# Opening of a three-block transformer kernel re-ordered, and one layer's modulation products moved by a chunk

### What does this kernel compute?

```python
def adaln(cvec, w, b):
    m = jax.nn.silu(cvec) @ w + b
    return jnp.split(m, 3, axis=-1)
...
        shift, scale, gate = adaln(c, ada_w[i], ada_b[i])
        cshift, cscale, cgate = adaln(c_ctx, ada_w[i], ada_b[i])
        h = rms_norm(x, pre_g[i]) * (1.0 + scale) + shift
        hc = rms_norm(xc, pre_g[i]) * (1.0 + cscale) + cshift
...
    def project(t):          # t is h, then hc
        p = t @ w_in
        q, k, v, z = jnp.split(p, ...)
```

### Which lines change?

First weights: load 0 is cut into strips 0-1 and strips 2-3, the context moves between them, and the second part comes after modulation(1). In chunk 0 TensorE computes the 256 x tokens' strips ahead of the context's, one k at a time; ScalarE and VectorE interleave their rounding accordingly. The four "ada1" chunks stand after "in0" chunks 1 to 4 in place of 0 to 3, in the computation and in the order of the loads; the transposition of their result goes from unit (4, 1) to (5, 1).

```diff
-BESIDE_IN0 = {(c, 3): ("ada1", c) for c in range(4)}
-COLUMNS_IN0 = (4, 1)
+BESIDE_IN0 = {(c + 1, 3): ("ada1", c) for c in range(4)}
+COLUMNS_IN0 = (5, 1)
...
+            first = half_src(*loads[0])[0]
             modulation(0)
-            stream(0)
+            sp.dma_start(raw_view(0)[:, 0:2, :], first[:, 0:2, :]).then_inc(s_firstin, 16)
             for t in range(XT):
                 load(xs[:, XT + t, :], a["ctx"][0, t * P:(t + 1) * P, :], s_ctxin)
             modulation(1)
+            sp.dma_start(raw_view(0)[:, 2:4, :], first[:, 2:4, :]).then_inc(landed[0], 16)
             modulation(2)
...
-                if loads[n] == ("ada1", 1, 0):
+                if loads[n] == ("ada1", 0, 0):
...
+            X, CONTEXT = range(XT), range(XT, NT)
+            first_units(X, (0, 1))
             ada_half("ada0", 1, 0)
             stay_awake(5, 4)
+            norm0_part(0, 1)
+            ada_half("ada0", 1, 1)
+            norm0_part(1, 1)
+            mod_columns(0, 1)
+            first_units(CONTEXT, (0, 1))
+            first_units(X, (2,))
+            ada_half("ada0", 2, 0)
+            first_units(X, (3,))
+            ada_half("ada0", 2, 1)
+            for s in range(2):
+                norm0_part(2, s)
+            mod_columns(0, 2)
+            first_units(CONTEXT, (2, 3))
...
             first_hi(0, 0)
-            round_block(0, 2)
-            round_block(0, 3)
             act.wait_ge(s_ctxin, 16 * XT)
             norm0_square(2)
             norm0_square(3)
             first_hi(0, 1)
             move(mod_rows(0, 1), ("ada0", 1, 0), n=P)
+            round_block(0, 2)
             first_hi(1, 0)
+            round_block(0, 3)
             first_hi(1, 1)
```

More of the change, by code:

```diff
@@ L203, in banks_plan @@
                 gemm_unit("in0", c, t)
-            if (c, t) == (0, 3):
+            if (c, t) == (1, 3):
                 put(("ada1", 3, 0), 6)
@@ L450, in block_kernel @@
         s_gatein = sem("first_gate_chunk_in")
+        s_firstin = sem("first_weight_blocks_in")
         N_CIN, N_VEC, N_LATE = 3, 4, 10
@@ L660, in _ @@
             modulation(3)
-            for n in range(2, RAW):
-                stream(n)
-            for n in range(RAW, len(loads)):
-                if loads[n] == ("ada1", 1, 0):
+            for n in range(2, len(loads)):
+                if loads[n] == ("ada1", 0, 0):
                     b, at = place[("ada0", 1, 0)]
@@ L1032, in _, with first_units @@
             stay_awake(1, 6)
-            for t in range(XT):
-                gemm_unit("in0", 0, t, ks=range(0, 2))
+            def first_units(tiles, ks):
+                for k in ks:
+                    for t in tiles:
+                        gemm_unit("in0", 0, t, ks=[k])
+            X, CONTEXT = range(XT), range(XT, NT)
+            first_units(X, (0, 1))
             ada_half("ada0", 1, 0)
             stay_awake(5, 4)
[L1037 to L1054, removed]
+            norm0_part(0, 1)
[11 more added lines that the diff above has]
+            first_units(CONTEXT, (2, 3))
+            ada_half("ada0", 3, 0)
+            first_units(X, (4, 5))
+            ada_half("ada0", 3, 1)
+            for s in range(2):
+                norm0_part(3, s)
+            mod_columns(0, 3)
+            first_units(CONTEXT, (4, 5))
+            first_units(X, (6, 7))
             def scores0(p):
@@ L1469, in round_block @@
                 g, at = h, load_no[halves[h]]
-                act.wait_ge(landed[at % RAW], landed_at[at])
+                if h == 0 and kk < 2:
+                    act.wait_ge(s_firstin, 16)
+                else:
+                    act.wait_ge(landed[at % RAW], landed_at[at])
                 hi, weights = (part[:, kk * COLS:(kk + 1) * COLS] for part in split_parts(g)[0][0:2])
@@ L1569, in unit0 @@
                     round_context(n)
-                if (c, t) == (HALF_KT, 0):
+                if (c, t) == (HALF_KT + 1, 0):
                     move(mod_rows(1, HALF_KT - 1), ("ada1", HALF_KT - 1, 0))
@@ L2172, in first_sums, with first_lo @@
                                                   op0=ALU.add, op1=ALU.mult).then_inc(s_mod, 1), s_mod)
-            def first_lo(n, s):
-                name = ("norm0", s, n)
+            def first_lo(n, s, block):
+                name, k = ("norm0", s, n), 2 * n + block
                 tokens = tile_cols(XT * s, XT)
-                dve.wait_ge(*seq.last)
[L2178 to L2188, removed]
+                if block:
+                    dve.wait_ge(s_hi0, feature0_no(s, k) + 1)
+                    seq.freed(dve.tensor_scalar(sc[:, 4 + k % 4, tokens], psum[:, place[name][0], tile_cols(XT, XT)],
+                                                mod[:, 0, 0, k, s:s + 1], mod[:, 0, 1, k, s:s + 1], ALU.mult, ALU.add)
+                              .then_inc(bank_free(name), 1), name)
+                else:
+                    dve.wait_ge(s_f0, 2 * n + s + 1)
+                dve.wait_ge(*seq.last)
+                seq.note(dve.tensor_tensor(act_lo[:, k, tokens], sc[:, 4 + k % 4, tokens], act_hi[:, k, tokens].bitcast(F32),
+                                           ALU.subtract).then_inc(s_lo0, 1), s_lo0)
             def split_block(h, kk):
@@ L2202, in split_block, with first_los @@
                     done_halves[0] += 1
+            def first_los(n):
+                for part in range(2):
+                    for block in range(2):
+                        first_lo(n, part, block)
             first_sums(0)
             split_block(0, 0)
+            first_lo(0, 0, 0)
             split_block(0, 1)
-            first_lo(0, 0)
+            first_lo(0, 0, 1)
+            norm_in("norm0", range(XT, NT))
+            for block in range(2):
+                first_lo(0, 1, block)
+            first_sums(1)
             split_block(0, 2)
+            first_lo(1, 0, 0)
+            first_lo(1, 0, 1)
             split_block(0, 3)
[L2210 to L2214, removed]
+            for block in range(2):
+                first_lo(1, 1, block)
             first_sums(2)
@@ L2217, in _ @@
             split_block(1, 1)
-            first_lo(2, 0)
-            first_lo(2, 1)
+            first_los(2)
             split_block(1, 2)
@@ L2222, in _ @@
             first_sums(3)
-            first_lo(3, 0)
-            first_lo(3, 1)
+            first_los(3)
             split_through(2)
```

### Where does the old version spend its time?

One profiled execution on the slowest core, in us unless ns is written; L12 is line 12 of the kernel. 1 busy time (PEld: TensorE's weight loads), 2 busy tenths in 40 slices (PEclk: granted clock), 3 DMA queues, 4 the chain that ended last, 5 costly groups with the idle time before them and its releaser, 6 DMA issues.

```text
span 776.8 us, 11220 instructions
## 1 busy us (share of the span) xinstructions
PE 765.9 (99%) x4137; PEld 614.1 (79%) x4137; DVE 550.8 (71%) x985; ACT 392.8 (51%) x749; POOL 42.0 (5%) x55
## 2 busy tenths in 40 slices
PE   8999999999999999999999999999999999999998
PEld 6668777887777788867788888787788888888886
DVE  3455998987677867599757766998977554554553
ACT  4462223338788765556656656634444444434341
POOL 0120000000001010111100002200100000000000
PEclk9999999999999999999999999999999999999999
DMA  9995555333000085149221054963325845665611
GB/s 326 360 381 186 212 217 189 113 122 118 2 1 1 1 327 209 60 162 349 70 94 58 9 183 166 376 203 107 109 66 178 271 163 165 206 209 181 205 63 55
DMA packets 72409, 125.78 MB, mean 162 GB/s; under 512 B 2842, under 2 KB 36844, under 8 KB 71204
## 3 DMA queue, kind: packets, MB, share of 16 engines
q1 hardware_dynamic: 71504, 123.00, 45.8%
q10 hardware_dynamic: 388, 1.08, 0.4%
q0 software_dynamic: 464, 0.98, 0.4%
HBM read 123.99 MB, written 1.06 MB: 161 GB/s over the span
## 4 chain that ended last, share of the span: by engine, by line
PE 83%; DVE 8%; ACT 3%; DMA 3%; issue 2%; SPq 0%; POOL 0%; DVEq 0%; ACTq 0%
PE psum L871 18%; PE psum L873 17%; PE psum L872 16%; PE psum L1067 3%; PE psum L1092 3%; DMA raw<-in_a_w_in 3%; PE psum L993 3%; PE psum L1387 3%; PE psum L1388 3%; PE psum L1386 3%; PE psum L860 2%; PE psum L1165 2%; PE psum L861 2%; PE psum L862 2%; DVE w_lo L2004 2%
## 5 line engine op out<-in xcount | busy, mean ns | idle before, releaser
L872 PE MATMUL psum<-w_lo,act_hi 128*128 128x512 f32 (+1 forms) x624 | 242.0, 388 | 0.0
L871 PE MATMUL psum<-w_hi,act_hi 128*128 128x512 f32 (+1 forms) x584 | 237.5, 407 | 2.6 <-DVE act_lo L2187 2.4
L873 PE MATMUL psum<-w_hi,act_lo 128*128 128x512 f32 (+1 forms) x584 | 227.0, 389 | 0.0
L2004 DVE TENSOR_TENSOR w_lo<-raw,w_hi 128x2048 fp32r<-128x2048 f32 (+1 forms) x68 | 153.2, 2261 | 62.1 <-ACT w_hi L1425 62.1
L1425 ACT ACTIVATE w_hi<-raw 128x2048 fp32r<-128x2048 f32 (+1 forms) x72 | 136.3, 1896 | 65.5 <-PE psum L873 30.9
L871 PEld LDWEIGHTS psum<-w_hi,act_hi 128*128 128x128 f32 x584 | 109.7, 188 | 37.2 <-issue 13.3
L872 PEld LDWEIGHTS psum<-w_lo,act_hi 128*128 128x128 f32 x624 | 117.5, 188 | 20.5 <-issue 0.5
L873 PEld LDWEIGHTS psum<-w_hi,act_lo 128*128 128x128 f32 x584 | 109.6, 188 | 23.4
L1973 POOL TENSOR_TENSOR rstd<-ms,half_neg 128x1 f32<-128x1 f32 (+3 forms) x38 | 35.5, 936 | 520.6 <-DVE ms L2045 520.5
L860 PE MATMUL psum<-act_hi,w_hi 128*128 128x512 f32 x128 | 50.6, 395 | 0.5 <-DVE w_lo L2004 0.5
L861 PE MATMUL psum<-act_lo,w_hi 128*128 128x512 f32 x128 | 50.0, 390 | 0.0
(11 more groups left out here) (295 smaller groups left out, 1124.7 us busy)
## 6 DMA issues: line engine op xcount, KB each, us to landing
raw<-in_a_w_in SPq DMA_DIRECT2D x16, 1024.0 KB, 9.3
raw<-in_ada_w SPq DMA_DIRECT2D x14, 1024.0 KB, 5.2
raw<-in_w_out SPq DMA_DIRECT2D x12, 1024.0 KB, 5.5
raw<-in_w_gate SPq DMA_DIRECT2D x22, 512.0 KB, 4.1
raw<-in_w_up SPq DMA_DIRECT2D x22, 512.0 KB, 5.2
raw<-in_w_down SPq DMA_DIRECT2D x11, 1024.0 KB, 4.9
raw<-in_b_w_in SPq DMA_DIRECT2D x10, 1024.0 KB, 7.6
raw<-in_w_in SPq DMA_DIRECT2D x10, 1024.0 KB, 6.1
```

Source lines behind the costliest of these rows:

```text
L871: pe.matmul(oh, x_hi, hi, start=(k == 0), stop=False)
L872: pe.matmul(o[:, 0:n], x_hi, lo, start=False, stop=False)
L873: mm = pe.matmul(oh, x_lo, hi, start=False, stop=(k == KT - 1))
L2004: ins = dve.tensor_tensor(rest, weights, hi.bitcast(F32), ALU.subtract)
```

### How fast was the old version?

| | before |
|---|---|
| time, median of 3 runs | 779.05 us |
| the profiled execution | 778.93 us, its span 776.8 us |
| PE (TensorE matmul) busy | 765.9 us, 99% |
| DVE (VectorE) busy | 550.8 us, 71% |
| ACT (ScalarE) busy | 392.8 us, 51% |
| granted TensorE clock, all 40 slices | 9 tenths or more |
| DMA, 8 to 62 us | 354 to 400 GB/s, 128 to 174 us: 155 to 165 GB/s |
| 1 MB loads of out-projection weights, issue to landing, median | 5.5 us |
| a split of half a chunk, mean | ACT 1.90 us, then DVE 2.26 us |
| a 128x512 matmul, start to start | 0.23 us |

### Did it help?

The edit cost 1.8% of the run time.

The changed kernel takes 792.65 us (median of 5 runs, 792.24 to 794.1), beside 779.05 us before (778.64 to 779.8, 5 runs): ratio 1.0178, 95% interval 1.0167 to 1.019. It is slower by 13.6 us. The span of the profiled execution went from 776.8 to 790.5 us.

The account below looks back on a forecast made before the run. TensorE was taken to set the pace (99% busy). Waits of 5 and 9 us at chunk 5, less 3 us from the opening, gave 11 us slower, a little less at attention's start: 789.5 us, range 785.5 to 793.5.

Parts of the forecast that it names:

- its mechanism: Between chunks 4 and 5: load 20, chunk 5's first half, waits for load 14, chunk 4's own; 11 us slower in all.
- the gain of the opening: Chunk 0: smaller first weight strips and x strips filling waits end it about 3 us sooner.
- Where the second wait comes from: Chunk 5's second half: VectorE stands still through chunk 4, then needs about 12 us between splits; TensorE waits about 9 us.
- Sizes of the waits: TensorE at chunk 5: about 5 us for the first half of the weights, about 9 us for the second.
- chunk 0 ends sooner, so all behind it does: After chunk 0: its end about 3 us sooner counted in full, as -3 in the sum.
- the case that I gave as the other side: Chunk 5's weights in time, VectorE having slack, and the opening's 3 us stay: 776 us; chance of faster 6%.
- a small allowance: At attention's start: a little less than 11 us slower where that start had waited for VectorE anyway; no size given.

### Why was the prediction right, and what it missed?

The prediction was 789.5 us, 785.5 to 793.5, slower at 91%; measured were 792.65 us, against 779.05 before. It was right in its mechanism, left out the clock, and booked the gain of the opening for a reason that does not hold by itself.

**The main cause.** The change put four loads (the second layer's modulation and the gate sums' weights) between chunk 4's and chunk 5's projection weights. Before, there were two (the gate sums'). The weights go through a ring of six buffers, and a load waits for the use of the load six before it. So chunk 5's first half now waits for the buffer of chunk 4's own first half and is issued at 143.35 us, 2.6 us before chunk 4 ends, where it had been issued at 128.49, at chunk 4's beginning. With the gate sums' two loads moved behind chunk 5's weights, and nothing else but the sums that use them, the kernel took 776.17 us, 16.5 us less than the change and 0.35% under the kernel before. With the modulation moved and the old opening kept it took 796.02 us.

**Where the second wait comes from, right.** The weights have to be split into a rounded part (ScalarE) and the rest (VectorE). I said that both engines ask for that half already after the first of chunk 4's four units, unit (4, 0), and stand still, and that VectorE then has about 12 us of work before it can split chunk 5's second half. The trace shows 17.16 us of idle VectorE in chunk 4 and 12.07 us between the splits. With the two engines asking only after the last unit, (4, 3), the kernel took 783.55 us and of the two waits at chunk 5 only the first was left.

**Sizes of the waits, right in their sum.** Said: landing 5.5 us after the issue, ready 7 us after the chunk's end, TensorE's waits 5 us for the first half and 9 us for the second. Measured: landing after 5.50 us, ready 7.1 us after the chunk's end (153.10, less 145.97), waits of 5.36 and 7.23 us. The second is shorter because nine of the 12 products ahead of it ran at half clock: the 12 took 4.6 us and not 2.7, and used up more of the same time. From the modulation's end (147.89 us) to the second wait's end (165.22) it is 17.3 us, of which the 12 products need 2.7 at full clock: 14.6 lost, 14 forecast.

**The clock, missed.** The sum had no term for the clock. It is granted at 1.00 until TensorE's wait, and after some idle time at half, 1.2 GHz instead of 2.4. Windows of 3 us of the changed kernel (busy times of TensorE, its weight loads, VectorE, ScalarE and GpSimd, then the granted clock, DMA share and GB/s):

```profile
147.00:150.00 3.00, 0.90 (x12) 0.00 (x0) 0.00 (x0) 1.13 (x1) 0.00 (x0) 1.00 1.03 371
150.00:153.00 3.00, 0.00 (x0) 0.00 (x0) 2.19 (x1) 1.36 (x3) 0.00 (x0) 0.53 1.05 404
153.00:156.00 3.00, 2.75 (x7) 2.20 (x8) 2.71 (x8) 0.06 (x1) 0.00 (x0) 0.50 1.02 373
156.00:159.00 3.00, 2.00 (x7) 1.28 (x5) 2.79 (x6) 2.43 (x3) 0.00 (x0) 0.83 0.04 16
...
165.00:168.00 3.00, 2.78 (x7) 2.20 (x8) 2.71 (x8) 0.00 (x0) 0.00 (x0) 0.50 0.00 0
168.00:171.00 3.00, 3.00 (x9) 2.38 (x8) 2.35 (x6) 1.24 (x4) 0.00 (x0) 0.56 0.00 0
171.00:174.00 3.00, 3.00 (x14) 2.45 (x14) 2.73 (x6) 2.15 (x2) 0.00 (x0) 1.00 0.00 0
```

Behind the first wait (nine slow products) this was free, since VectorE's split set the end of the second. Behind the second, 12 products took 5.3 us (165.22 to 170.51) instead of 2.7, which is 2.6 us on the path. With idle products put into both waits the products behind them ran at 0.23 us, attention started 1.9 us sooner, counted from the modulation, and the kernel took 791.25 us. The Trainium skill, "TensorE: Matmul & The Clock Gate", Part 1, names these two as the levels between which the array's activity switches the clock, the lower one for an idle array; it gives 426.7 ns from start to start for 512 columns at the lower one. The trace agrees: 0.42 to 0.43 us.

**The opening, size right, reasoning incomplete.** I gave 3 us for chunk 0's earlier end, measured were 3.55; and I booked them as the opening's own, to be added to whatever the modulation does. They are not. With the opening alone, the modulation in its old place, the kernel took 779.27 us, no faster than before: TensorE then waited 3.2 us in chunks 1 to 3 for splits of VectorE. The one in chunk 1 (1.14 us) was late because its bytes were. Those in chunks 2 and 3 belong to a series in which VectorE has no idle time, and the series hangs on chunk 2's bytes, which ScalarE got at 67.2 us (66.7 before, 61.2 in the change). The step that failed is "chunk 0 ends sooner, so all behind it does". It came out right in the changed kernel only because the modulation's bytes had also left the busy opening. In that order of loads the case that I gave as the other side, 776 us with chunk 5's weights in time, was the right figure: the kernel with the gate sums' bytes moved behind them took 776.17. The match is in part luck, as the 3.55 us lost 0.8 in a wait in chunk 1 that I had not foreseen.

**The sum.** To attention's start, in us: opening -3.55; a wait in chunk 1 for its second half's split, +0.8, not foreseen; the old kernel's wait of 0.49 in chunk 3, gone; waits at chunk 5 +14.6; half clock behind them +2.6. Together +14.0, and attention starts 188.92 - 174.95 = 14.0 us later. The forecast had -3, +14 and a small allowance, as attention's start was said to have waited for VectorE anyway; in the kernel before it had not (no idle time stands at 174.95 us). The time came out 3.2 us above it, of which the clock is most.

### What carries over to other kernels?

Where loads of several kinds share one ring of n buffers in one fixed order, count for each load which use frees its buffer, that of load i - n. Moving some loads back by a step can make a chunk's weights wait for the chunk before them, and an engine whose program asks for them early then turns 5 us of late bytes into more than 14, because its other work stands behind the request. A stage that becomes shorter passes its gain on only if the next limit (here VectorE, and ahead of it the order of the bytes) starts sooner too: look at what the stage behind it waits for, and not at TensorE's busy share. To a forecast wait of TensorE add the slower products at half clock behind it, unless a later wait of TensorE covers them.

### What did the runs show of the hardware?

- TensorE's granted clock was still 1.00 in the window from 147 to 150 us, of which it was idle for 2.1 us, and 0.53 in the next 3 us; with 20 idle products in that wait it stayed at full (1.00 on average over that run, 0.23 us from product to product). The products stayed 0.42 to 0.43 us apart from 153.82 to 156.80 us behind the first wait, and from 165.82 to 170.51 us behind the second.
- In the changed kernel the slower products behind the first wait cost no time, as VectorE's work set the end of the second. With the second wait gone (the engines asking later, 783.55 us) nine such products took 3.9 us in place of 2.0, with nothing to cover them. So half clock was a loss where TensorE was what the rest waited for.
- Waits on buffers are taken by the queue that issues: SyncE held everything behind load 20 in its order, and the chain shows 5.50 us from the issue at 143.35 to ScalarE's start at 148.87 us. The Trainium skill, "DMA: Bandwidth & Descriptors", section "Anatomy of one DMA — SWDGE (gpsimd) path", states that DMA engines don't wait on semaphores, the issuing sequencer does ahead of the dispatch; the trace agrees, as chunk 5's issue stands at 143.35 us, when its buffer came free, and not with the issues at 119.47.
